# Taking the identity products out of TensorE's waits for the norms, in an eight-core decoder step

## Chip, cores and metric

The kernel runs on all 8 cores of one Trainium2 chip. Each core holds its own 64 tokens and streams all weights for itself. No core waits for another. The metric is the device time in microseconds (us) of the slowest core. In the profile, cores 0 to 3 are one die and cores 4 to 7 the other.

## What is computed

One inference step of a two-layer decoder trunk, in 32-bit floats. Each layer is four sub-layers, each between two RMS norms:

```python
for i in range(DEPTH):                                  # DEPTH = 2, D_MODEL = 1024, D_FF = 2816
    f = swiglu(rmsnorm(h, g_f1_pre[i]), w_f1_gate[i], w_f1_up[i], w_f1_down[i])
    h = h + 0.5 * rmsnorm(f, g_f1_post[i])
    mo, a1, a2, a3 = mixer(rmsnorm(h, g_mix_pre[i]), bpool[i], bsc[i], bcf[i], pos0, P, i)
    h = h + rmsnorm(mo, g_mix_post[i])
    f = swiglu(rmsnorm(h, g_f2_pre[i]), w_f2_gate[i], w_f2_up[i], w_f2_down[i])
    h = h + 0.5 * rmsnorm(f, g_f2_post[i])
    gate = sigmoid(rmsnorm(h, g_ple_pre[i]) @ w_ple_gate[i])
    h = h + rmsnorm((p[i] @ w_ple_proj[i]) * gate, g_ple_post[i])
return rmsnorm(h, g_final), ...                          # and the new states of the mixer's branches
```

The mixer has one input projection, three branches (pooling, short convolution, 31-tap convolution with a layer norm), three gates and one output projection. Nothing in the change touches a value of the output.

## The kernel before, in words

**The stream.** All weights come as 210 chunks of 1 MB (four blocks of 128x512), in the order in which they are used. SyncE (SP) issues them one after another, and before chunk c it waits for two things: that chunk c-4 has landed (L445), and that the buffer of chunk c is free again. In the first stage the buffer is free when VectorE has split the old chunk (`lo_ready`, L449), later when TensorE has multiplied with it (`chunk_done`, L451). The ring has 10 buffers at first. From the end of the first stage (chunk 44) on there are 16.

**The wide stage**, chunks 0 to 44, computes layer 0 up to the mixer's inputs, for 94 tokens (64 and the 30 before them that the convolution needs). Here each chunk is split into a high and a low part by ScalarE (L680) and VectorE (L867), and every block is three matmuls in fp32r (L519, L520, L521). **The narrow stages** after it work for 64 tokens with plain fp32, two matmuls side by side in the two halves of the array (L514). Two blocks of a chunk make four records there.

**A norm** follows each of the eight "post" chunks: chunk 32 (wide, `wide_post`) and chunks 66, 100, 104, 137, 171, 205 and 209 (narrow, `post`). The next matmuls need the normed activations, so TensorE waits. For the narrow ones ScalarE sums the squares (L766), TensorE adds the two halves of the features with one small matmul (`row_stat`, L554), VectorE makes the variance (L930), GpSimd takes the power -0.5 (L1105), VectorE scales and adds to `ht` (L992), TensorE transposes `ht` back (L570), and VectorE writes the next operand `xb` (L1000). For the wide one TensorE sums squares over tiles with `stat` (L547, two output columns each), spreads the factor with `spread_out` (L598), VectorE updates `h` (L960, L963), ScalarE squares it (L762, L763), and two more `stat` follow for the next norm.

**The identity products.** In between, TensorE runs `keep_warm` (L557 to L561): a wait for the accumulator of the job before, then 4, 4 or 10 products of the 128x128 identity matrix with itself, into an accumulator that the next job clears. Each fp32 product is two records in the trace. `wide_post` has 4 before the first `stat`, 4 behind it and 10 behind `spread_out`. Each `post` has 4 before `row_stat` and 4 behind it. That is 18 + 7 x 8 = 74 products, 148 records.

Every engine's order is that of the program. So what stands on TensorE in front of a `stat` or `row_stat` is finished before it.

The last norms are those of chunk 205 (layer 1's second feed-forward), of chunk 209 (the last four chunks, `pg`), and the final one.

Of the kernel before, what the change touches and what calls it, by code (L numbers as in the profile page):

```python
# [27 lines left out]
P = 128  # L28
# [148 lines left out]

FLIGHT = 4

WARM = dict(squares=4, rms=4, x=10)  # L180
SPLIT = [c for c, row in enumerate(CHUNKS) if any(JOBS[b.q].kind == "wide" for b in row)]
SPLIT_AT = {c: n for n, c in enumerate(SPLIT)}

# [57 lines left out]
def build(nc, x, par, rows_dram, p, pool_w, hist_dram, stream, y, states):  # L241
    with ExitStack() as ctx:
        def sb(name, cols, dt=F32, where=ctx):
            return where.enter_context(nc.sbuf_tensor(name, [P, *cols], dt))
# [55 lines left out]
        ident = sb("ident", [P])  # L300
# [3 lines left out]
        rms = sb("rms", [len(EVENTS)])  # L304
# [4 lines left out]
        NACC, NFM, TURNB, STATB = 3, 3, 6, 7  # L309
# [27 lines left out]
        def acc(q, rows, cols=slice(0, BANK)):  # L337
            return ps[rows, q % NACC, cols]

        def acc_used(q):  # L340

            j = JOBS[q]
            if q in TURNED:
                return z_ready, TURNED[q] + 1
            if q in GATED:
                return gate_ready, GATED[q] + 1
            if q in OUT:
                return out_done, OUT[q] + 1
            if j.ph == "proj":
                return ple_ready, j.L + 1  # L350
            return post_taken, TAKEN[j.L, POSTS.index(j.ph)] + 1
# [106 lines left out]
        def _(pe):  # L458
# [82 lines left out]
            def stat(r, first, cols, ready, halves, tiles=DT):  # L541
                of = sq if tiles == DT else sq_ln

                for k in range(tiles):
                    if k % (DT // 2) == 0:
                        pe.wait_ge(ready, halves - (tiles - 1 - k) // (DT // 2))
                    mm = pe.matmul(ps[0:cols, STATB, 2 * r:2 * r + 2], of[:, k, first:first + cols], ones[:, 0:2],  # L547
                                   start=k == 0, stop=k == tiles - 1, skip_group_check=True)
                mm.then_inc(stat_full, 1)

            def row_stat(r, ready, count):

                pe.wait_ge(ready, count)
                pe.matmul(ps[:, STATB, 2 * r:2 * r + 2], fold[:, :],  # L554
                          ss[:, r:r + 1].broadcast_to([P, 2]), start=True, stop=True, skip_group_check=True).then_inc(stat_full, 1)

            def keep_warm(q, count):  # L557

                pe.wait_ge(*acc_used(q - NACC))
                for _ in range(count):  # L560
                    pe.matmul(acc(q, slice(0, P), slice(0, P)), ident[:, :], ident[:, :], start=True, stop=True, skip_group_check=True)  # L561

            def to_features(use, src, ready, first):

                if USE[use]:
                    pe.wait_ge(*bank_taken(USE[use] - 1))
                for part in range(2):
                    pe.wait_ge(ready, first + part + 1)
                    for k in range(2 * part, 2 * part + 2):
                        mm = pe.transpose(ps[:, TURNB, k * P:(k + 1) * P], src[:, k * P:(k + 1) * P], ident[:, :])  # L570
                mm.then_inc(bank_full, 1)
# [23 lines left out]
            def spread_out(r, t):  # L595

                pe.wait_ge(rms_ready, r + 1)
                pe.transpose(spread(t), rms[0:t, r:r + 1].broadcast_to([t, P]), ident[0:t, 0:t]).then_inc(spread_full, 1)  # L598

            def wide_post():  # L600
                r = RMS[0, "post0"]
                q = Q[0, "f1_dn", 1] + 1
                keep_warm(q, WARM["squares"])
                stat(r, 0, WIDE, squared, 4)
                keep_warm(q, WARM["rms"])
                spread_out(r, WIDE)
                keep_warm(q, WARM["x"])

            def post(L, n):
                q = min(len(JOBS), Q[L, POSTS[n], 0] + 1)  # L610
                keep_warm(q, WARM["squares"])
                row_stat(RMS[L, f"post{n}"], ss_post, NARROW[L, n] + 1)
                keep_warm(q, WARM["rms"])
                if (L, n) != (DEPTH - 1, 3):
                    to_features(("x", *NEXT[L, n]), ht, ht_ready, 2 * NARROW[L, n])

# [4 lines left out]
            for c in range(NCHUNK):  # L621
# [9 lines left out]
                if c in ENDS:  # L631
                    if ENDS[c] in NARROW:
                        post(*ENDS[c])
                    else:
                        wide_post()
# [701 lines left out]
```

## Time and profile before

| | |
|---|---|
| median of 3 runs | 693.59 us (692.7 to 694.92) |
| the profiled execution | 699.88 us |
| its slowest core, first to last instruction | 698.3 us (core 3) |
| spans of cores 0, 1, 2 | 694.3, 694.5, 695.1 us |
| spans of cores 4 to 7 | 689.9, 690.3, 688.4, 690.2 us |
| mean granted clock, cores 0 to 3 and 4 to 7 | 0.804 to 0.823 and 0.961 to 0.969 |
| busy on core 3: TensorE, VectorE, ScalarE, GpSimd | 603.7, 198.3, 158.6, 75.4 us |
| read from HBM on core 3 | 223.17 MB |
| identity products (L561) on core 3 | 148 records |

The page is that of the slowest core. A granted clock of 1.00 is TensorE at 2.4 GHz, 0.50 is 1.2 GHz, and cores 0 to 3 show 0.81 for most of their work. Times of a row are from the start of the span. Rows with PE are matmuls, PEld their weight loads, DVE is VectorE, ACT ScalarE, POOL GpSimd.

### The profile page before, as it was taken

The page shows a single profiled execution, that of the slowest core. Times are in us where ns is not written, and L with a number is a line of the kernel's source. Part 1 is how long each engine was busy: PE and PEld are TensorE (multiplying, and loading weights), DVE is VectorE, ACT ScalarE, POOL GpSimd, SP SyncE. Part 2 cuts the span into 40 slices and gives each one's busy share as a digit, 9 for nine tenths or more (in the row PEclk, how much of TensorE's full clock was granted, in tenths as well). Part 3 has the DMA queues.
Part 4 walks back from the last instruction along what each step waited for, and adds up shares of the span by engine and source line. Part 5 has one row for each costly group of instructions (what it writes and reads, how often), then busy time and mean ns, then how long its engine had stood idle before and what let it go on. Part 6 is the DMA issues. An engine that isn't in the chain of part 4 may idle for free.

```text
span 698.3 us, 7596 instructions; the slowest of 8 cores (688.4 to 698.3 us)
## 1 busy us (share of the span) xinstructions
PE 603.7 (86%) x2429; PEld 271.7 (39%) x2429; DVE 198.3 (28%) x314; ACT 158.6 (23%) x213; POOL 75.4 (11%) x105
## 2 busy tenths in 40 slices
PE   2999999999999899887889876798878798887775
PEld 1677766866433333231343231232232232223233
DVE  3788877646631200000110000011621110000012
ACT  3777766355210101100011100011210001001001
POOL 0100000103850000000000000003750000000000
PEclk9988888678888888888878886888877788888887
DMA  8999999997999999999999999999999999999970
GB/s 258 342 343 342 331 329 338 342 340 244 314 338 321 341 337 345 344 330 343 341 337 344 339 340 333 336 344 340 344 328 320 340 339 335 335 334 336 343 272 15
DMA packets 31750, 225.47 MB, mean 323 GB/s; under 512 B 3536, under 2 KB 3664, under 8 KB 4832
## 3 DMA queue, kind: packets, MB, share of 16 engines
q1 hardware_dynamic: 31424, 223.45, 95.3%
q10 hardware_dynamic: 288, 1.54, 0.5%
q8 instruction: 21, 0.34, 0.2%
q14 instruction: 17, 0.14, 0.1%
HBM read 223.17 MB, written 1.80 MB: 322 GB/s over the span
## 4 chain that ended last, share of the span: by engine, by line
DMA 84%; PE 11%; issue 1%; DVE 1%; ACT 1%; SPq 1%; POOL 0%; POOLq 0%; ACTq 0%; DVEq 0%
DMA raw<-in_stream 66%; DMA more<-in_stream 18%; PE ps L519 2%; PE ps L521 2%; PE ps L520 2%; PE ps L514 2%; PE ps L561 1%; PE ps L547 1%; PE ps L503 1%; DVE w_lo L867 0%; POOL rms L1105 0%; ACT w_hi L680 0%; PE ps L536 0%; SPq L452 0%; DVE ht L992 0%
## 5 line engine op out<-in xcount | busy, mean ns | idle before, releaser
L514 PE MATMUL ps<-raw,xb 128*64 128x512 f32 x528 | 149.7, 709 | 16.2 <-DMA raw<-in_stream 13.1
L867 DVE TENSOR_TENSOR w_lo<-raw,w_hi 128x2048 fp32r<-128x2048 f32 (+2 forms) x71 | 102.8, 1453 | 37.2 <-ACT w_hi L680 36.9
L514 PE MATMUL ps<-more,xb 128*64 128x512 f32 x304 | 86.6, 706 | 13.5 <-DMA more<-in_stream 11.2
L680 ACT ACTIVATE w_hi<-raw 128x2048 fp32r<-128x2048 f32 (+1 forms) x44 | 82.4, 1876 | 50.7 <-DMA raw<-in_stream 31.6
L514 PEld LDWEIGHTS ps<-raw,xb 128*64 128x64 f32 x528 | 40.7, 154 | 104.4 <-issue 104.1
L1105 POOL TENSOR_TENSOR rms<-var,minus_half 128x1 f32<-128x1 f32 (+2 forms) x20 | 14.8, 743 | 560.9 <-DVE var L930 560.9
L519 PE MATMUL ps<-w_hi,xa 128*94 128x512 f32 x128 | 57.6, 450 | 13.1 <-DVE w_lo L867 13.0
L514 PE MATMUL ps<-raw,mid_main 128*64 128x512 f32 x168 | 50.4, 730 | 16.7 <-DMA raw<-in_stream 16.7
L886 DVE TENSOR_TENSOR gs<-ps,sig 128x256 f32<-128x256 f32 (+2 forms) x29 | 11.1, 383 | 179.8 <-ACT sig L728 178.9
L521 PE MATMUL ps<-w_lo,xa 128*94 128x512 f32 x128 | 56.3, 440 | 0.0
L520 PE MATMUL ps<-w_hi,xa 128*94 128x512 f32 x128 | 56.2, 439 | 0.0
L514 PEld LDWEIGHTS ps<-more,xb 128*64 128x64 f32 x304 | 23.5, 154 | 65.6 <-issue 65.4
L700 ACT ACTIVATE z<-ps,rms 128x512 f32<-128x512 f32 (+2 forms) x38 | 25.2, 664 | 101.9 <-PE ps L514 75.8
L1132 POOL TENSOR_TENSOR prod<-cseg,pars 128x496 f32<-128x496 f32 x32 | 37.1, 1186 | 10.4 <-DVE cc L1020 10.0
L514 PE MATMUL ps<-more,mid_main 128*64 128x512 f32 x96 | 28.0, 707 | 9.5 <-DMA more<-in_stream 9.5
L981 DVE TENSOR_TENSOR fg<-ps,gain 128x512 f32<-128x512 f32 x5 | 3.5, 691 | 114.1 <-ACT xm L766 114.1
L514 PEld LDWEIGHTS ps<-raw,mid_main 128*64 128x64 f32 x168 | 13.8, 158 | 50.9 <-issue 50.9
L519 PEld LDWEIGHTS ps<-w_hi,xa 128*94 128x94 f32 x128 | 24.0, 188 | 23.4 <-issue 14.4
L728 ACT ACTIVATE sig<-ps 128x256 f32<-128x256 f32 (+2 forms) x35 | 12.0, 344 | 84.9 <-PE ps L538 84.9
L561 PE MATMUL ps<-ident 128*128 128x128 f32 x148 | 27.8, 350 | 4.0 <-DVE part L974 4.0
L561 PEld LDWEIGHTS ps<-ident 128*128 128x128 f32 x148 | 24.4, 251 | 11.0 <-issue 11.0
L521 PEld LDWEIGHTS ps<-w_lo,xa 128*94 128x94 f32 x128 | 23.8, 186 | 10.5
(136 smaller groups left out, 476.9 us busy)
## 6 DMA issues: line engine op xcount, KB each, us to landing
raw<-in_stream SPq DMA_DIRECT2D x150, 1024.0 KB, 12.4
more<-in_stream SPq DMA_DIRECT2D x60, 1024.0 KB, 12.3
hist<-in_hist SPq DMA_DIRECT2D x2, 752.0 KB, 13.9
out_states<-hist ACTq DMA_DIRECT2D x2, 752.0 KB, 11.9
pw<-in_pool_w SPq DMA_DIRECT2D x2, 256.0 KB, 14.7
h<-in_x SPq DMA_DIRECT2D x1, 376.0 KB, 3.4
pars<-in_par SPq DMA_DIRECT2D x1, 348.5 KB, 4.6
out_y<-fg SPq DMA_DIRECT2D x1, 256.0 KB, 2.0
```

The source lines that it names most:

```text
L514: mm = pe.matmul(out, s, chunk(c, cols), start=b.start, stop=b.stop, skip_group_check=True)
L519: pe.matmul(out, s[:, 0:WIDE], hi, start=b.start, stop=False, skip_group_check=True)
L520: pe.matmul(out, s[:, WIDE:2 * WIDE], hi, start=False, stop=False, skip_group_check=True)
L521: mm = pe.matmul(out, s[:, 0:WIDE], lo, start=False, stop=b.stop, skip_group_check=True)
L561: pe.matmul(acc(q, slice(0, P), slice(0, P)), ident[:, :], ident[:, :], start=True, stop=True, skip_group_check=True)
L680: act.activation(w_hi[:, s % HOLD, cols], chunk(c, cols), ACT.Copy).then_inc(hi_ready, 2 // parts)
L700: act.activation(z[rows, n % 2, cols], acc(q, rows, cols), ACT.Copy, scale=scale).then_inc(z_ready, 1)
L728: act.activation(parts(sig, q), src, f).then_inc(sig_ready, 1)
L867: dve.tensor_tensor(w_lo[:, s % HOLD, cols], chunk(SPLIT[s], cols), w_hi[:, s % HOLD, cols].bitcast(F32), ALU.subtract).then_inc(lo_ready, ...
L886: a = step(dve.tensor_tensor(g, gate, parts(sig, q), ALU.mult))
L1105: pool.tensor_tensor(rms[0:rows, r:r + 1], var[0:rows, r:r + 1], minus_half[0:rows, :], ALU.pow).then_inc(rms_ready, 1)
L1132: pool.tensor_tensor(prod[:, n % 2, :].rearrange("p (s r k) -> p s r k", r=SLEN, k=CK), src, w, ALU.mult).then_inc(prod_ready, 1)
```

## The change

The constant `WARM`, the helper `keep_warm` and its five calls are deleted. With the products go the waits in front of them. Nothing else moves.

```diff
-WARM = dict(squares=4, rms=4, x=10)
...
-            def keep_warm(q, count):
-
-                pe.wait_ge(*acc_used(q - NACC))
-                for _ in range(count):
-                    pe.matmul(acc(q, slice(0, P), slice(0, P)), ident[:, :], ident[:, :], start=True, stop=True, skip_group_check=True)
-
...
             def wide_post():
                 r = RMS[0, "post0"]
                 q = Q[0, "f1_dn", 1] + 1
-                keep_warm(q, WARM["squares"])
                 stat(r, 0, WIDE, squared, 4)
-                keep_warm(q, WARM["rms"])
                 spread_out(r, WIDE)
-                keep_warm(q, WARM["x"])
 
             def post(L, n):
                 q = min(len(JOBS), Q[L, POSTS[n], 0] + 1)
-                keep_warm(q, WARM["squares"])
                 row_stat(RMS[L, f"post{n}"], ss_post, NARROW[L, n] + 1)
-                keep_warm(q, WARM["rms"])
```

## Rows read from the trace of the kernel before

**Rows 1.** The page, part 4: the chain that ended last, by engine.

```profile
DMA 84%; PE 11%; issue 1%; DVE 1%; ACT 1%; SPq 1%; POOL 0%; POOLq 0%; ACTq 0%; DVEq 0%
```

**Rows 2.** The view of all cores: span and mean granted TensorE clock.

```profile
core 3: 698.3 us, clock 0.804
...
core 7: 690.2 us, clock 0.969
```

**Rows 3.** Waits of SP's queue, 100 to 180 us: total, times, longest.

```profile
SPq L449 <- DVE w_lo L867: 12.0, 5, 3.1
SPq L451 <- PE ps L503: 9.3, 2, 7.6
```

**Rows 4.** The same view, 180 to 690 us, all its lines.

```profile
SPq L445 <- DMA raw<-in_stream: 256.9, 94, 7.3
SPq L445 <- DMA more<-in_stream: 164.5, 60, 4.0
```

**Rows 5.** The chain in order of time, core 3: start, length, what.

```profile
129.89 4.02 PE ps L561 x20
133.91 4.15 PE ps L547 x32
...
172.94 11.05 DMA raw<-in_stream
```

**Rows 6.** Timeline of core 3 in the wide norm: start, length, instruction, idle before.

```profile
125.62 0.48 ACT L757 ACTIVATE sq<-ps 128x376 f32<-128x376 f32 x1 [0.38 <-PE ps L536]
...
126.45 1.67 PE L547 MATMUL ps<-ones,sq 128*94 128x2 f32 x16
```

**Rows 7.** The same timeline on core 4.

```profile
129.35 0.27 PE L598 MATMUL ps<-ident,rms 94*128 94x94 f32 x1 [0.55 <-POOL rms L1105]
...
132.32 3.30 PE L547 MATMUL ps<-ones,sq 128*94 128x2 f32 x32 [0.37 <-ACT sq L763]
```

**Rows 8.** The chain in order of time, core 1.

```profile
131.22 3.28 PE ps L561 x20
134.50 3.63 PE ps L547 x32
```

**Rows 9.** Stretches of core 3: busy by engine, then granted clock, DMA share, GB/s.

```profile
130.00:131.00 1.00, 1.00 (x6) 1.00 (x6) 0.93 (x3) 0.00 (x0) 0.00 (x0) 0.50 1.08 336
133.00:134.00 1.00, 1.00 (x11) 1.00 (x9) 1.00 (x4) 0.16 (x1) 0.00 (x0) 0.78 1.00 328
137.00:138.00 1.00, 1.00 (x6) 1.00 (x6) 0.00 (x0) 0.00 (x0) 0.00 (x0) 0.50 1.05 385
...
143.00:144.00 1.00, 1.00 (x4) 0.64 (x3) 0.00 (x0) 0.57 (x1) 0.00 (x0) 0.70 1.02 336
```

**Rows 10.** Timeline of core 3 behind a long wait for a chunk.

```profile
432.43 7.92 PE L514 MATMUL ps<-raw,mid_main 128*64 128x512 f32 x22 [5.29 <-DMA raw<-in_stream]
```

**Rows 11.** Stretches of core 3 around that wait, columns as in rows 9.

```profile
430.00:432.00 2.00, 0.00 (x0) 0.00 (x0) 0.00 (x0) 0.00 (x0) 0.00 (x0) 0.51 1.01 365
```

**Rows 12.** Timeline of core 3 at the norm behind chunk 205.

```profile
673.02 1.36 PE L561 MATMUL ps<-ident 128*128 128x128 f32 x8
...
674.05 0.69 DVE L981 TENSOR_TENSOR fg<-ps,gain 128x512 f32<-128x512 f32 x1 [30.61 <-ACT xm L766]
...
677.76 2.33 PE L514 MATMUL ps<-raw,xb 128*64 128x512 f32 x8 [0.68 <-DVE xb L1000]
...
680.38 6.53 PE L514 MATMUL ps<-raw,xb 128*64 128x512 f32 x24
```

**Rows 13.** Timeline of core 0: the matmuls of the last chunk.

```profile
681.55 1.94 PE L514 MATMUL ps<-raw,xb 128*64 128x512 f32 x8 [0.30 <-DMA raw<-in_stream]
```

**Rows 14.** Timeline of core 3 at the norm behind chunk 209.

```profile
689.04 1.79 PE L561 MATMUL ps<-ident 128*128 128x128 f32 x8 [2.13 <-DVE part L974]
...
689.53 0.19 ACT L766 ACTIVATION_READ_ACCUMULATOR xm<-part 128x1 f32 x1
...
690.62 0.43 PE L554 MATMUL ps<-ss,fold 128*128 128x2 f32 x2
```

## The prediction, made before the changed kernel ran

> **What bounds the kernel now.** I read four views, in this order. The chain that ended last says that 84% of the span is the weight stream and 11% TensorE [rows 1]. So most of what TensorE does costs nothing, and the question is where the 11% lie. The view of all cores gives the second hint: cores with the clock near full level end 8 us before core 3, which has 0.80 [rows 2]. The stream is the same on all, so on core 3 TensorE's pace reaches the end somewhere. The waits of SP's queue say where. Between 100 and 180 us SP waits 12.0 us for VectorE's split and 9.3 us for TensorE before it may issue a chunk [rows 3]. From 180 us until the last chunk is issued it waits for nothing but chunks in flight [rows 4]. The chain agrees: from about 100 us it runs over TensorE, through the wide norm, until the stream takes over at 172.94 [rows 5]. Last, the timeline of the end: from the norm behind chunk 205 on, TensorE and the norms set the end [rows 12, 14], though on core 0 the last chunk lands only 0.3 us ahead of its matmuls, so there the stream is just as late [rows 13].
>
> So there are three kinds of places. (1) The wide norm, on cores with the low clock: what is saved or lost there moves the restart of the stream, and the end with it, one to one. (2) The five narrow norms in mid-stream: covered. (3) The tail: the norm behind chunk 205, the last four chunks, the last two norms.
>
> **The change, part by part.**
>
> *Five norms in mid-stream: 0.* The products vanish and the clock may fall there, but the cover is the stream: TensorE may fall behind by most of 16 buffers, and no wait of SP's queue for TensorE shows after 180 us [rows 4]. One stretch shows what a fallen clock does there. After 5.29 us without work the clock stood at half level, and the 22 matmuls behind took 7.92 us [rows 10, 11]. At the pace of the tail (24 in 6.53, 0.272 each [rows 12]) they would be 6.0. TensorE lost 1.9 us and the stream none. If that cover were gone each would cost those 1.9 us.
>
> *Wide norm, products before the first stat: -1.1.* The second half of the squares is ready at 125.62 + 0.48 = 126.10, the stat ran from 126.45 to 128.12 [rows 6]. It has 16 records of 1.67/16 = 0.104 us. The first eight need only the first half, so without products in front they are done when the second half comes, and the stat ends about 126.15 + 0.8 = 126.95, which is 1.1 us earlier. The least is the shift of its start, 0.3.
>
> *Wide norm, products behind spread_out: -1.3 or -0.6.* From the end of spread_out to the start of the two stats the twenty records take 4.02 us on core 3 [rows 5] and 3.28 on core 1 [rows 8]. They run at half level at first [rows 9]. What the stats really need is the other engines' way (h, then its squares): on core 4 from 129.35 + 0.27 = 129.62 to 132.32, 2.7 us [rows 7]. Saved: 4.02 - 2.7 = 1.3 on core 3, 3.28 - 2.7 = 0.6 on core 1.
>
> *Wide norm, the clock: +1.3 or +1.8.* Against that stands what the products do for the clock. On core 3 it was at half level at 130, came back during the products at about 133, and fell again by 137 behind the stats, which are thin [rows 9]. Without them I take it to stay at half level through both stats. Their 32 records at 0.104 x 0.81/0.50 = 0.17 us are 5.4 us, against 4.15 [rows 5] and 3.63 [rows 8]: 1.3 and 1.8 us lost. The fp32r matmuls behind ran at half level in the kernel before too, from about 138 until 143.3 [rows 9], and should again, for a while that depends on where the next rise comes. I take 0, between -1 and +1 (half of the 5.4 us x (1 - 0.50/0.81) = 2.1 that it costs now).
>
> The wide norm thus sums to -1.1 - 1.3 + 1.3 = -1.1 on core 3 and -1.1 - 0.6 + 1.8 = +0.1 on core 1. I take -0.5, the middle, for any of them may be the slowest; bounds -2 and +2.
>
> *Norm behind chunk 205, the products themselves: 0.* The variance stands behind VectorE's fg (674.05 to 674.74), which needs only ScalarE's sum. The row_stat was through by then [rows 12]. The eight products behind it end before the transposes begin.
>
> *Norm behind chunk 205, the clock: +1.9.* This is the term that decides. The last matmul of chunk 205 ends at about 673.0, the next begins at 677.76 [rows 12]. With the products taken out, 4.7 us are left with one small row_stat and two pairs of transposes. The nearest row is the wait above: 5.29 us without work, clock at half level, 1.9 us lost in the matmuls behind [rows 10, 11]. The 32 records of the last four chunks (2.33 + 6.53 us) are on the path. The lower end is 0 (no fall), the upper is a stretch as long as the one of the wide stage, 5.5 us, for 2.1 at 0.81, or 5.5 x 0.5 = 2.7 on a core at full level. I take 1.9, the price of the row that the gap resembles most. The stream covers little of it: on core 0, where the last chunk is latest, 0.3 us [rows 13]. The trace of before agrees so far with the rule of the Trainium skill, page "TensorE: Matmul & The Clock Gate", Part 1 (What's actually happening), that half rate is the default and activity lifts it. By that rule it is this change's cost, and a sum without it would be 1.9 lower.
>
> *Norm behind chunk 209: -0.5.* Here the first four products stand on the path. ScalarE's sum is there at 689.72, but row_stat's matmul comes at 690.62, behind the products [rows 14]. Behind chunk 205 the matmul follows the sum by 0.3 us or less, which would make it 690.05. So 0.55 is gained, less 0.1 for a row_stat at half level. The last four products end before the final norm's row_stat: 0.
>
> **Sum** for the profiled execution: -0.5 + 0 + 1.9 - 0.5 = +0.9, from 699.88 us (span 698.3, 1.6 around it) to 700.8. The profiled execution was 6.3 us over the median of the runs shown. The same +0.9 on that median, 693.59, gives 694.5 us.
>
> **The rivals.**
>
> *A. The clock doesn't fall in the tail.* The gap is 4.7 us and not 5.29, and the transposes lie in it. Then +1.9 goes: -1.0, 692.6 us. The products themselves speak against: behind chunk 209 eight of them took 1.79 us on core 3, against 1.36 behind chunk 205 [rows 12, 14], so the clock fell there even with them, after a shorter pause of the matmuls (686.9 to 689.0 [rows 12, 14]). Chance 0.15.
>
> *B. The clock falls in neither place, or its fall is worth nothing.* Then only the queueing is left: -1.1 - 1.3 - 0.5 = -2.9, 690.7 us. It speaks for it that TensorE is not busy in earnest in the norms anyway; against, that the half level is read at 130 and 137 even with the products [rows 9]. Chance 0.10.
>
> *C. Slower: the wide norm stays at half level from its start.* If the clock falls before the first stat, this takes 16 x 0.17 = 2.7 instead of 1.67, which turns 1.0 of the gain back, and if the rise behind the norm comes one such stretch later, the fp32r matmuls lose another 2.1. With the tail: -0.5 + 1.0 + 2.1 + 1.9 - 0.5 = +4.0, 697.6 us. It decides as soon as the matmuls behind the wide norm stay at half level for more than the 5.4 us of now on the slowest core, since the stream starts again only when TensorE is through [rows 3, 5]. Against it: the rise came within 5.4 us of dense matmuls in the row of before. Chance 0.13.
>
> *D. The 0.81 goes.* Rows: the cores of the second die, near full level, end 8 us earlier [rows 2]. If fewer products let the first die go to full level too, its span becomes theirs, and 4 to 8 us go: 685.6 to 689.6, say 688. Against it: 0.81 stands in stretches of the stream where there is no product at all. The Trainium skill's page on the clock gate, Part 1 (Seeing it yourself), ascribes such a third level to a limit on current when several cores of a die run dense matmuls. Chance 0.04.
>
> That the deletion does nothing isn't a case, as 148 records simply go.
>
> **How the numbers follow.** Forecast 0.58, A 0.15, B 0.10, C 0.13, D 0.04. Two runs of this kernel can be told apart from about 0.3%, 2.1 us: faster is below 691.5, slower above 695.7. The forecast's own spread (wide norm -2 to +2, tail 0 to 2.7) puts 0.13 of its 0.58 above 695.7. So slower is 0.13 + 0.13 = 0.26, faster is B and D, 0.14, and 0.60 is left for the same. The range goes from 691.6, below A and the forecast's low end, to 697.6, C; outside it are B, D and what is worse than C, not quite 0.2.
>
> **What would show it.** In the profile after: no line L561; between chunk 205's last matmul and the next about 4.7 us still, then a granted clock of 0.50 and eight matmuls in about 3.4 us instead of 2.33; row_stat behind chunk 209 some 0.5 us after the sum's start of read-out; in the wide norm the first stat ending 1 us earlier after the transposes, the two stats at 5.4 us, and the end of the stats within 1 us of before; SP's waits after 180 us for landings only. The prediction is wrong if the clock stays up in the tail (A), if the wide stage moves by more than 2 us (C), or if a wait of SP for TensorE shows up behind one of the covered norms.

## The result, and the profile after

| | before | after |
|---|---|---|
| median, us (9 runs each) | 693.59 | 696.50 |
| ratio, 95% interval | | 1.0039 (1.0023 to 1.0054) |
| the profiled execution, us | 699.88 | 699.73 |
| its slowest core | core 3, 698.3 | core 2, 698.2 |
| TensorE busy there, us | 603.7 | 538.3 |
| granted clock, cores 0 to 3 / 4 to 7 | 0.80 to 0.82 / 0.96 to 0.97 | 0.90 to 0.91 / 0.90 to 0.94 |

The change makes the kernel 0.39% slower, about 2.7 us (1.6 to 3.7), although TensorE has 65 us less to do on the core shown. The products themselves were 27.8 us of it, by the page. Most of the rest fits the higher granted clock of the core shown (0.903 against 0.804), as the two pages show different cores in different executions.

The chain that ended last is nearly the same, as against [rows 1]:

```profile
DMA 83%; PE 12%; issue 2%; DVE 1%; ACT 1%; SPq 0%; POOL 0%; POOLq 0%; ACTq 0%; DVEq 0%
```

SP's queue on core 2, 100 to 180 us, as against [rows 3] (total, times, longest):

```profile
SPq L444 <- DMA raw<-in_stream: 64.2, 25, 3.7
SPq L450 <- PE ps L502: 4.4, 2, 3.1
SPq L448 <- DVE w_lo L855: 1.5, 3, 0.9
```

It waits for TensorE and VectorE here for 5.9 us, where core 3 of before had 21.3 in its two long groups. From 180 us on it again waits for landings alone, 252.8 + 167.7 us against 256.9 + 164.5 [rows 4]. So none of the loss shows in these waits.

The loss is in the tail. Timeline of core 2 after, from the norm behind chunk 205 to the end (L513 is L514 of before, L553 is `row_stat`, L563 the transposes):

```profile
669.34 2.33 PE L513 MATMUL ps<-raw,mid_main 128*64 128x512 f32 x8 [0.92 <-DMA raw<-in_stream]
...
672.60 0.40 PE L553 MATMUL ps<-ss,fold 128*128 128x2 f32 x2 [0.93 <-ACT xm L754]
672.63 0.69 DVE L969 TENSOR_TENSOR fg<-ps,gain 128x512 f32<-128x512 f32 x1 [29.84 <-ACT xm L754]
...
674.81 1.09 PE L563 MATMUL ps<-ident,ht 128*128 128x128 f32 x4 [1.81 <-DVE ht L980]
...
676.58 3.68 PE L513 MATMUL ps<-raw,xb 128*64 128x512 f32 x8 [0.68 <-DVE xb L988]
...
680.71 6.74 PE L513 MATMUL ps<-raw,xb 128*64 128x512 f32 x24
...
690.39 0.40 PE L553 MATMUL ps<-ss,fold 128*128 128x2 f32 x2 [2.94 <-ACT xm L754]
...
693.69 0.55 PE L553 MATMUL ps<-ss,fold 128*128 128x2 f32 x2 [2.91 <-ACT xm L754]
```

The eight matmuls behind the norm take 3.68 us against 2.33 [rows 12], and `row_stat` waits for ScalarE's sum alone. The stretches of the same core show why (columns as in rows 9):

```profile
673.00:674.00 1.00, 0.00 (x0) 0.00 (x0) 0.38 (x2) 0.00 (x0) 0.47 (x1) 0.81 0.83 262
674.00:676.00 2.00, 1.09 (x4) 0.61 (x4) 0.88 (x2) 0.72 (x2) 0.08 (x1) 0.57 0.81 336
676.00:677.00 1.00, 0.42 (x2) 0.32 (x4) 0.76 (x2) 0.00 (x0) 0.00 (x0) 0.50 0.13 49
...
680.00:681.00 1.00, 1.00 (x6) 0.80 (x6) 0.11 (x1) 0.00 (x0) 0.00 (x0) 0.50 0.00 0
681.00:682.00 1.00, 1.00 (x4) 0.17 (x3) 0.05 (x1) 0.00 (x0) 0.55 (x1) 0.72 0.00 0
682.00:684.00 2.00, 2.00 (x10) 0.65 (x8) 0.00 (x0) 0.00 (x0) 0.00 (x0) 0.81 0.00 0
```

The clock goes to half level (1.2 GHz) between 674 and 676, in the pause behind chunk 205, and comes back between 681 and 682. On all eight cores the first eight matmuls took 3.30 to 3.68 us. Before, it was 1.94 us on the six cores whose clock was at full level there and 2.33 on the two at 0.81.

From the start of chunk 205's last matmuls to the end of the last fg, core 3 of before needs 695.91 - 670.76 = 25.2 us and core 2 of after 695.80 - 669.34 = 26.5. Both have 0.81 there. The difference of 1.3 is 1.35 for the eight matmuls, 0.2 for the 24, 0.2 for the transposes, 0.3 for two `row_stat` at half level, less 0.8 behind chunk 209. At full level it is more. Core 1 needs 22.3 us before and 24.8 after, from the same two ends of its chain. The other cores agree: from the end of chunk 205's matmuls to the end of the last 24, they need 12.2 to 14.6 us before and 13.5 to 16.0 after.

In the wide norm, the chain of core 2 reads:

```profile
132.21 6.10 PE ps L546 x32
...
168.29 10.61 DMA raw<-in_stream
```

The two stats take 6.10 us on seven cores and 6.11 on one, against 4.15 and 3.63 [rows 5, 8] and 3.30 at full level [rows 7]. The clock is at half level through them:

```profile
126.00:128.00 2.00, 1.76 (x20) 1.54 (x18) 1.90 (x3) 2.00 (x3) 0.00 (x0) 1.00 1.03 377
128.00:129.00 1.00, 0.02 (x1) 0.00 (x0) 0.36 (x2) 0.69 (x1) 0.54 (x1) 0.66 0.99 352
129.00:130.00 1.00, 0.39 (x1) 0.18 (x1) 0.80 (x2) 0.00 (x0) 0.00 (x0) 0.50 1.05 320
...
140.00:142.00 2.00, 2.00 (x6) 1.37 (x5) 0.39 (x1) 0.00 (x0) 1.32 (x2) 0.51 1.05 307
142.00:143.00 1.00, 1.00 (x6) 0.65 (x5) 0.00 (x0) 0.00 (x0) 0.00 (x0) 1.00 0.94 320
```

### The profile page after: what moved, and what is told of

Its sections match the earlier page's. It is cut to its first block, busy times and chain, and to the rows that moved or that the text cites. A ratio compares the mean times of both kernels' runs of the same rounds, so it can differ in the third digit from the quotient of the medians.

```text
span 698.2 us, 7283 instructions; the slowest of 8 cores (689.6 to 698.2 us)
## 1 busy us (share of the span) xinstructions
PE 538.3 (77%) x2281; PEld 234.2 (34%) x2281; DVE 198.9 (28%) x314; ACT 158.5 (23%) x213; POOL 74.8 (11%) x105
## 4 chain that ended last, share of the span: by engine, by line
DMA 83%; PE 12%; issue 2%; DVE 1%; ACT 1%; SPq 0%; POOL 0%; POOLq 0%; ACTq 0%; DVEq 0%
DMA raw<-in_stream 50%; DMA more<-in_stream 33%; PE ps L518 2%; PE ps L519 2%; PE ps L520 2%; PE ps L513 2%; PE ps L546 1%; ACT w_hi L668 1%; DVE w_lo L855 1%; PE ps L502 1%; ACT xm L754 0%; POOL rms L1093 0%; PE ps L535 0%; PE ps L553 0%; DVE ht L980 0%
## 5 line engine op out<-in xcount | busy, mean ns | idle before, releaser
L513 PE MATMUL ps<-raw,xb 128*64 128x512 f32 x528 | 138.2, 655 | 30.8 <-DMA raw<-in_stream 27.4
L513 PE MATMUL ps<-more,xb 128*64 128x512 f32 x304 | 78.8, 650 | 21.3 <-DMA more<-in_stream 19.3
L513 PEld LDWEIGHTS ps<-raw,xb 128*64 128x64 f32 x528 | 38.8, 145 | 109.5 <-issue 109.1
L1093 POOL TENSOR_TENSOR rms<-var,minus_half 128x1 f32<-128x1 f32 (+2 forms) x20 | 14.6, 731 | 566.0 <-DVE var L918 566.0
L518 PE MATMUL ps<-w_hi,xa 128*94 128x512 f32 x128 | 53.6, 419 | 15.6 <-DVE w_lo L855 15.4
L874 DVE TENSOR_TENSOR gs<-ps,sig 128x256 f32<-128x256 f32 (+2 forms) x29 | 11.1, 384 | 179.6 <-ACT sig L716 178.7
L513 PE MATMUL ps<-raw,mid_main 128*64 128x512 f32 x168 | 44.8, 657 | 22.1 <-DMA raw<-in_stream 22.1
L519 PE MATMUL ps<-w_hi,xa 128*94 128x512 f32 x128 | 52.4, 409 | 0.0
L520 PE MATMUL ps<-w_lo,xa 128*94 128x512 f32 x128 | 52.1, 407 | 0.0
L688 ACT ACTIVATE z<-ps,rms 128x512 f32<-128x512 f32 (+2 forms) x38 | 25.2, 663 | 97.3 <-PE ps L513 76.8
L513 PEld LDWEIGHTS ps<-more,xb 128*64 128x64 f32 x304 | 22.4, 144 | 66.8 <-issue 66.6
L513 PE MATMUL ps<-more,mid_main 128*64 128x512 f32 x96 | 26.9, 684 | 11.3 <-DMA more<-in_stream 11.3
L518 PEld LDWEIGHTS ps<-w_hi,xa 128*94 128x94 f32 x128 | 21.5, 168 | 27.3 <-issue 19.3
L513 PEld LDWEIGHTS ps<-raw,mid_main 128*64 128x64 f32 x168 | 12.9, 146 | 51.8 <-issue 51.8
L754 ACT ACTIVATE xm<-ps 128x512 f32<-128x512 f32 x5 | 3.0, 597 | 108.4 <-PE ps L513 108.4
L1008 DVE TENSOR_REDUCE cc<-prod 128x16 f32<-128x496 f32 x32 | 21.0, 666 | 19.6 <-POOL prod L1120 19.6
L520 PEld LDWEIGHTS ps<-w_lo,xa 128*94 128x94 f32 x128 | 21.3, 166 | 9.9 <-issue 0.8
## 6 DMA issues: line engine op xcount, KB each, us to landing
raw<-in_stream SPq DMA_DIRECT2D x150, 1024.0 KB, 12.5
```

The source lines that it names most:

```text
L513: mm = pe.matmul(out, s, chunk(c, cols), start=b.start, stop=b.stop, skip_group_check=True)
L518: pe.matmul(out, s[:, 0:WIDE], hi, start=b.start, stop=False, skip_group_check=True)
L519: pe.matmul(out, s[:, WIDE:2 * WIDE], hi, start=False, stop=False, skip_group_check=True)
L520: mm = pe.matmul(out, s[:, 0:WIDE], lo, start=False, stop=b.stop, skip_group_check=True)
L688: act.activation(z[rows, n % 2, cols], acc(q, rows, cols), ACT.Copy, scale=scale).then_inc(z_ready, 1)
L874: a = step(dve.tensor_tensor(g, gate, parts(sig, q), ALU.mult))
```

## The experiments

The theory, T: the loss is the clock, which falls in the pause behind chunk 205 when nothing dense fills it. Rivals: W, the wide norm carries the loss; M, the five norms in mid-stream are not covered after all; Q, what matters is TensorE's queue, not how dense its products are. Each kernel below is compared with the kernel before on the same chip, in five rounds. The chips differ (medians of before 690.85, 702.68 and 701.93 us), so only ratios are compared between groups. The lines of code shift: in these kernels L516 is the L514 of before, L549 the `stat` matmul, L556 `row_stat`, L565 the identity products and L574 the transposes. In all of them each norm has its own number of products:

```diff
-WARM = dict(squares=4, rms=4, x=10)
+WARM_WIDE = (4, 4, 10)              # before stat, behind it, behind spread_out
+WARM = {}                           # (layer, norm): (before row_stat, behind it)
+WARM_ELSE = (4, 4)
```

### One place at a time

**Behind chunk 205 only.**

```diff
-WARM = {}
+WARM = {(1, 2): (0, 0)}
```

> Products removed only in the norm behind chunk 205; all others stay. Theory T (the clock in the tail): the clock falls in the gap behind chunk 205, the first eight matmuls of the last four chunks take about 3.6 us instead of 2.0 to 2.3, and the whole is +2.0 us (ratio 1.003). Theory W (the wide norm carries the cost): +0 to +0.5 us. Theory M (the norms in mid-stream are not covered): +0 to +0.5 us.

Ratio 1.0032 (1.0013 to 1.0050): 2.2 us of 690.85. The chain of its slowest core, core 0, which is at full level otherwise:

```profile
666.16 1.95 PE ps L516 x8
...
671.24 1.10 PE ps L574 x4
...
673.00 3.68 PE ps L516 x8
676.68 0.52 PE ps L556 x2
677.20 5.52 PE ps L516 x24
```

The same from wide_off, below, where the products are kept (core 3, its slowest, at full level too):

```profile
666.52 1.95 PE ps L516 x8
...
671.59 0.82 PE ps L574 x4
...
673.08 1.94 PE ps L516 x8
675.01 0.31 PE ps L556 x2
675.33 5.33 PE ps L516 x24
```

The granted clock is 0.50 from 671 to 677 us on the first core and 1.00 throughout on the second. The pieces differ by 0.28 + 1.74 + 0.21 + 0.19 = 2.4 us, the size of the measured loss. This is theory T; W and M would leave it near zero.

**The wide norm only.**

```diff
-WARM_WIDE = (4, 4, 10)
+WARM_WIDE = (0, 0, 0)
```

> Products removed only in the wide norm behind chunk 32. Theory T: the two stats run at half level (6.1 us), but what the products cost in front of them is saved, so 0 to +0.7 us on the whole. Theory W: +2 us or more, with longer waits of SP for TensorE between 150 and 175 us. Theory M: 0.

Ratio 1.0001 (0.9985 to 1.0017), so W has no more than 1.2 us. Its stats take 6.10 us, as in after (core 0):

```profile
131.57 6.10 PE L549 MATMUL ps<-ones,sq 128*94 128x2 f32 x32 [2.70 <-ACT sq L767]
```

But the waits of SP between 100 and 180 us are longer than on the cores of before with the high clock. On core 5 of wide_off:

```profile
SPq L447 <- DMA raw<-in_stream: 45.1, 19, 3.0
SPq L451 <- DVE w_lo L871: 13.4, 6, 3.1
SPq L453 <- PE ps L505: 6.8, 2, 5.5
SPq L453 <- PE ps L523: 0.7, 1, 0.7
```

On core 4 of before, which kept full level:

```profile
SPq L445 <- DMA raw<-in_stream: 69.3, 26, 3.3
SPq L451 <- PE ps L503: 0.7, 1, 0.7
```

So a core at full level does lose here. From the end of the transposes to the end of the two stats, core 4 of before needs 125.63 to 135.62, 10.0 us, and core 0 of wide_off 125.80 to 137.67, 11.9. A core at 0.81 in before needs 12.5 (core 3, 125.52 to 138.06) or 11.5 (core 1, 126.62 to 138.13), so it loses little or nothing.

The loss of the first kind isn't seen at the end. The matmuls of chunk 205 end at 664.4 us on the average of the eight cores of wide_off, and at 664.3 and 664.1 us in n205_off and n209_off, which ran on the same chip and keep the products of the wide norm. That is one execution each, in which the cores lie up to 8 us apart. Where on the way these 2 us are made up was not tried.

**The five norms in mid-stream only.**

```diff
-WARM = {}
-WARM_ELSE = (4, 4)
+WARM = {(1, 2): (4, 4), (1, 3): (4, 4)}
+WARM_ELSE = (0, 0)
```

> Products removed only in the five norms in mid-stream (chunks 66, 100, 104, 137, 171). Theories T and W: 0 within 0.1%, with no wait of SP for TensorE after 190 us. Theory M: +2 us or more, with waits of SP for chunk_done behind one of these norms.

Ratio 1.0006 (0.9988 to 1.0024). SP's waits from 185 to 690 us, all lines:

```profile
SPq L447 <- DMA raw<-in_stream: 248.3, 92, 6.1
SPq L447 <- DMA more<-in_stream: 165.4, 60, 5.0
```

There is no wait for TensorE, and none on the other seven cores, so M falls as a mechanism. The interval alone would allow 1.7 us.

**Behind chunk 209 only.**

```diff
-WARM = {}
+WARM = {(1, 3): (0, 0)}
```

> Products removed only in the norm behind chunk 209. By the traces of before and after: row_stat's matmul starts about 0.15 us after ScalarE's read-out instead of behind eight product records, which gives 0.1 us on a core whose clock is up there and 0.8 us on one where it fell; against it the row_stat of the final norm is 0.2 us slower at half level. Sum -0.6 to +0.1 us, too small for a ratio; the trace must show it. A theory that the products are pure queueing on this path expects -1 us.

Ratio 1.0010 (0.9989 to 1.0032), inconclusive as expected. The chain on core 5, its slowest:

```profile
682.33 0.73 ACT xm L770 x2
683.20 0.37 PE ps L556 x2
683.97 0.56 POOL rms L1109
...
686.46 0.57 PE ps L556 x2
```

From the start of the sum to GpSimd it is 1.64 us. Core 0 of before, with its products at full level, needs 685.55 to 687.26, 1.71. The removal gains 0.1 there, and the last `row_stat` gives 0.2 back (0.57 against 0.37 on core 0 of before). Only where the clock had already fallen, as on core 3 of before, does it gain: 688.99 to 691.46 is 2.47, and 0.8 of it goes.

### What it is in the products that counts

**Thin products.** Behind chunk 205 ten products of two columns stand for the eight of 128:

```diff
-WARM = {}
+WARM = {(1, 2): (5, 5)}
...
-                    pe.matmul(acc(q, slice(0, P), slice(0, P)), ident[:, :], ident[:, :], start=True, stop=True, skip_group_check=True)
+                    pe.matmul(acc(q, slice(0, P), slice(0, cols)), ident[:, :], ident[:, 0:cols], start=True, stop=True, skip_group_check=True)
...
+                keep_warm(q, WARM.get((L, n), WARM_ELSE)[0], 2 if (L, n) in WARM else P)
...
+                keep_warm(q, WARM.get((L, n), WARM_ELSE)[1], 2 if (L, n) in WARM else P)
```

> Behind chunk 205 the eight products of 128 columns are replaced with ten products of two columns, which keep TensorE's queue as busy for about as long but do little in the array; all other norms as in before. Theory T (the clock, held by dense products): the clock falls as if nothing were there, the first eight matmuls of the last four chunks take 3.0 to 3.7 us, and the whole is +2 us (1.003). Rival Q (it is enough that TensorE has an instruction at work, or the order of its queue matters): eight matmuls in 1.95 us, and 0 on the whole.

Ratio 1.0026 (1.0008 to 1.0043). Timeline of core 2:

```profile
674.85 1.28 PE L565 MATMUL ps<-ident 128*128 128x2 f32 x10
...
675.99 0.36 PE L556 MATMUL ps<-ss,fold 128*128 128x2 f32 x2
...
676.21 1.26 PE L565 MATMUL ps<-ident 128*128 128x2 f32 x10
...
678.06 1.08 PE L574 MATMUL ps<-ident,ht 128*128 128x128 f32 x4 [0.59 <-DVE ht L996]
...
679.82 3.68 PE L516 MATMUL ps<-raw,xb 128*64 128x512 f32 x8 [0.68 <-DVE xb L1004]
```

The queue is filled for as long as by the wide ones (1.28 and 1.26 us against 1.16 and 1.14), and still the clock falls, on core 2 to 0.50 from 678 to 684 us. The eight matmuls took 2.94 to 3.68 us on the eight cores. So Q is out. What held the clock in before is that the products are dense, that is, 128 columns wide and not two.

**One group of four.** Behind chunk 205 only the later, or only the earlier group:

```diff
-WARM = {}
+WARM = {(1, 2): (0, 4)}             # late205
+WARM = {(1, 2): (4, 0)}             # early205
```

> Behind chunk 205 only the four products ahead of row_stat are removed, the four behind it stay; all other norms as in before. If four products hold the clock: 0, eight matmuls in 1.95 us. If the clock needs both groups: it falls on some or all cores, eight matmuls in 3 to 3.7 us there, up to +2 us on the whole. I expect a fall on some of the cores, and +0.5 to +1.5 us.

> Behind chunk 205 only the four products behind row_stat are removed, the four ahead of it stay; the counterpart of late205, where the clock fell on four of eight cores. If the clock goes by how long TensorE has had nothing dense before the matmuls, this leaves the longer gap (about 3.3 us): it falls on more cores than with the late four, eight matmuls in 3 to 3.7 us there, +1 to +2 us on the whole. If it goes by the number of products alone: four of eight cores again, +1.5 us.

Ratios 1.0025 (1.0007 to 1.0042) and 1.0028 (1.0008 to 1.0048). With the late four the clock held on four of eight cores. Here is one of each, cores 2 and 7:

```profile
674.19 1.14 PE L565 MATMUL ps<-ident 128*128 128x128 f32 x8
...
677.66 1.94 PE L516 MATMUL ps<-raw,xb 128*64 128x512 f32 x8 [0.68 <-DVE xb L1004]
```

```profile
678.81 1.14 PE L565 MATMUL ps<-ident 128*128 128x128 f32 x8
...
682.31 3.68 PE L516 MATMUL ps<-raw,xb 128*64 128x512 f32 x8 [0.68 <-DVE xb L1004]
```

With the early four it held on one core of eight. That is what was expected if the longer pause is the worse one (seven falls against four), but with one traced execution of each it isn't shown. In the time both cost nearly the full price. The metric is the slowest core, so a few fallen cores can be enough if one of them is among the last. In late205 the slowest core, 7, is a fallen one.

### Putting one place back, and a new arrangement

**The changed kernel with the products behind chunk 205 back.**

```diff
-WARM_WIDE = (4, 4, 10)
-WARM = {}
-WARM_ELSE = (4, 4)
+WARM_WIDE = (0, 0, 0)
+WARM = {(1, 2): (4, 4)}
+WARM_ELSE = (0, 0)
```

> The changed kernel with the products behind chunk 205 alone put back (4 and 4); wide norm, mid-stream norms and the one behind chunk 209 have none. Theory T: the loss is gone, 0 to +0.5 us on before (0.2 us of it from the final row_stat at half level). Theory W or M, or a sum of small losses: +1 us or more stays.

Ratio 1.0002 (0.9980 to 1.0024). Eight of the 74 products are enough to be back at the time of before, within the interval. The eight matmuls took 1.94 or 2.33 us on seven cores and 3.63 on one.

**An arrangement by the findings.**

```diff
-WARM_WIDE = (4, 4, 10)
-WARM = {}
-WARM_ELSE = (4, 4)
+WARM_WIDE = (0, 8, 10)
+WARM = {(1, 2): (4, 4), (1, 3): (0, 8)}
+WARM_ELSE = (0, 0)
```

> An arrangement by the findings: no product ahead of the first stat in the wide norm and eight behind it (10 behind spread_out as before), none in mid-stream, 4 and 4 behind chunk 205, 0 and 8 behind chunk 209. Expected against before: up to -1 us from the wide norm where SP waits for TensorE on the slowest core, 0 to -0.6 behind chunk 209 with the final row_stat at 0.37 us again; -0.5 us in all, inside the noise. If it is slower by 1 us or more, the products of mid-stream do matter.

Ratio 0.9993 (0.9978 to 1.0007), not different from before. On core 4, its slowest, the clock fell behind chunk 205 although both groups stand there:

```profile
676.11 1.14 PE L565 MATMUL ps<-ident 128*128 128x128 f32 x8
...
679.60 3.61 PE L516 MATMUL ps<-raw,xb 128*64 128x512 f32 x8 [0.68 <-DVE xb L1004]
```

So the products there are enough on most cores, not on all: over before and the five kernels that keep both groups, the eight matmuls fell to half level on 2 of 48 cores. Neither fall, in this run and in only205, came with a measurable loss over the twelve executions of its kernel, so one fallen core in one trace says little of the median. Without dense products, in after (twice), n205_off and thin205, it is 32 of 32.

**The changed kernel again**, on the chip of early205:

> The changed kernel once more, beside early205. By the single parts (+0.32% behind chunk 205, 0.01% wide norm, 0.06% mid-stream, 0.1% behind chunk 209) the whole is +0.3 to +0.5%. In the trace all eight cores should take more than 2.9 us for the first eight matmuls behind chunk 205.

Ratio 1.0040 (1.0018 to 1.0062), and 3.22 to 3.68 us for the eight matmuls on all cores. The parts alone add up to 0.32 + 0.01 + 0.06 + 0.10 = 0.49%, each with an interval of about 0.2, and the first of them is the only one clear of zero.

## The prediction, step by step

The measured time is in the range of 691.6 to 697.6 us, which it owes to the width of that range. The forecast itself, +0.9 us and "within 0.3%" as the likeliest, was too low by a factor of three. It came out slower by 0.39%, to which I had given 0.26.

- *Where the time is bound:* held. SP waits for TensorE only in the first stage, and the tail sets the end.
- *Five norms in mid-stream, 0:* held. mid_off measured +0.06% (-0.12 to +0.24), without a wait for TensorE. The one such wait after 185 us in the changed kernel is 0.4 us, on core 7 of after_again, and waits of 0.3 us show in wide_off and thin205 too, which keep these products.
- *Behind chunk 205, the products themselves, 0:* held. The variance follows VectorE's fg with or without them.
- *Behind chunk 205, the clock, +1.9:* right mechanism, size a little low. Measured alone it is 2.2 us, and 2.4 in the pieces of the chain at full level. I had taken the price from a core at 0.81. Most cores have full level in the tail, where half level costs the half and not 0.38 of the time, and I had left out the transposes and the two `row_stat`.
- *Behind chunk 209, -0.5:* this term failed in size. It was read from the one core whose clock had fallen ahead of `row_stat` even with the products. A core at full level gains 0.1, and the last `row_stat` gives back 0.2: +0.1 in place of -0.5.
- *Wide norm, -0.5:* wide_off measured +0.1 us (-1.0 to +1.2). The saved queueing is there, if smaller. The first stat of core 2 ends 128.02 - 125.32 = 2.7 us after the transposes begin, against 127.81 - 124.63 = 3.2 on core 4 and 129.22 - 125.56 = 3.7 on core 1 of before: 0.5 to 1.0, not 1.1. And the two stats at half level take 6.1 us, not the 5.4 that I had from scaling by the clock. I had also reckoned with cores at 0.81 alone. From the end of the transposes to the end of the stats core 2 of after needs 12.0 us, against 12.5 and 11.5 on cores 3 and 1 of before: -0.5 and +0.5, not -1.1 and +0.1. Against core 4, at full level before, it is +2.0. By the time of wide_off the term is about 0, and why the +2.0 doesn't reach the end stays open.

With these sizes the sum is 0 + 2.2 to 2.4 + 0.1, that is +2.3 to +2.5, inside the measured 1.6 to 3.7. The forecast was missed by two net gains of 0.5 us, which the slowest core of before may have had and a core at full level has not, and by a price some 0.4 too low.

The rivals: A and B fell, as the clock fell on all cores in both places, and the fall behind chunk 205 has its price. C did not happen in the profile. The first stat of core 2 took 1.46 us, and the half level behind the stats ended at 142, 3.7 us after their end. On other cores it came in part. On core 5 the first stat took 2.69 us, and the stretch from the transposes to the end of the stats 13.6 us against 11.1 before. That is more than the 2 us that I had set as its sign, but wide_off, where core 5 needs 13.5, measured no price. D had its premise fulfilled without its result. All eight cores were at full level in the wide norm of after, and the kernel wasn't faster. In exchange both dies had 0.81 at other times.

## What to carry to other kernels

In this kernel, filler that keeps TensorE's clock up was worth nothing measurable where a transfer hides the matmuls behind it, and worth the slow stretch (2.2 us) where these matmuls set the end. So put it where a pause is followed by dense work on the path, and only there: eight products of 74 did it here. Fill with products that are dense, not with ones that only occupy the queue. And price such an edit on the clock level that most cores have at that place, not on the core that the page happens to show.

## What the runs showed that I had not expected

- The level of 0.81 belongs neither to a die nor to the kernel. The means of cores 0 to 3 were 0.80 to 0.82 before and 0.90 to 0.91 after. In mid_off core 5 had 0.813 with a span of 693.9 us and core 4 0.817 with 685.7. A low mean clock alone didn't make a core slow.
- Sums over two output columns (the `stat` matmuls) take 0.19 us a record at half level (6.10/32) and 0.10 at full level (3.30/32), but on core 3 of before the clock falls while they run (0.81 from 135 to 136 us, then 0.66, then 0.50). They cost more at the low level, and in 6.10 us of them it didn't rise.
